# Moving output transposes behind the projection products, and the causal mask from TensorE to VectorE, in a two-layer hybrid decoder step

## The chip, the cores and the metric

The kernel runs on one core of a Trainium2 chip. The metric is device time in microseconds (us) of one launch. Engines are TensorE (PE in the profile, with its weight loads as PEld), VectorE (DVE), ScalarE (ACT), GpSimd (POOL) and SyncE (SP), which here only issues DMAs.

## The reference, cut to what matters

Two layers over a prompt of 1024 tokens and 8 sampled tokens with paged caches. Each layer projects the normalised input to a pooling part and to queries, keys and values of four attention heads; then comes an output projection and a gated convolution FFN. The part that the change touches is the prompt's causal differential attention, with two score maps (c = 0, 1) per head:

```
s = jnp.einsum('bqhcd,bkhcd->bhcqk', q, k).astype(F32) * (HEAD_DIM ** -0.5)
mask = k_pos[None, :] <= q_pos[:, None]
s = jnp.where(mask, s, -jnp.inf)
p = jax.nn.softmax(s, axis=-1)
a = p[:, :, 0] - lam * p[:, :, 1]
return jnp.einsum('bhqk,bkhe->bqhe', a.astype(v.dtype), v)
```

Each output row is then RMS-normalised and goes through the output projection. The sampled tokens attend to 1024 cached positions each, in 8 pages that are gathered by table.

## The kernel before, in words

Every engine has its own instruction list, written out by hand, and the lists meet in semaphores. Each of the 8 PSUM banks has a full and a free semaphore; whoever writes a bank next first waits until its last use is freed (`claim`).

A head (`it` counts the heads of both layers) runs in eight steps s = 0 to 7, one for each block of 128 query rows, in the order 7, 0, 6, 1, 5, 2, 4, 3: a step handles between 1 and 8 key blocks. Heads 0 to 2 of a layer are the ordinary ones; the last is `final` in the code and has the output projection as its filling. In an ordinary head's step s TensorE does the following, in this order.

- The scores of step s+1 (`scores`, two maps, in banks 2-3 and 4-5). The last block on the diagonal gets two more products per step: the identity times the causal mask, in bf16, accumulated on top (L691). Masked entries get 2^100; the sign is turned round, so a row's minimum is what the softmax subtracts.
- The transposes of the probabilities of step s (`turn_p`, L699, bank 6), between portions of the "fill": products of the next head's key, query and value projection (L575, or L592 for the values of the last head), in numbers given by `FILL`.
- The transpose of the normalised output of step s-1 (`turn_out`, L721, bank 6), then the rest of the fill.
- The weighted sum over the values (`weigh`, L710, bank 7) for step s.

VectorE takes the minima of the scores (`maxima`, L2282), normalises the output of step s-1 (`normalise`, L2308, which frees bank 7), and joins the two probability maps of step s+1 (`combine`, L2291 to L2298, which frees bank 4). In between it does the sampled tokens' work: eight key sums over cached pages per head (`k_sum`, L2323, spread over the steps by `KEYS_IN`), their minimum (`soft_minima`, L2339), its spreading (`soft_least`, L2344 and L2346, and `soft_shift`, L2352 to L2358), the sums and weights (`soft_sums`, `soft_weights`, L2371 to L2380), and the rotation of the next head's keys (`rope_k`, L2177 to L2186) and queries (`rope_q_parts`, L2180 and on). ScalarE takes the exponentials (`exps`, L1697 and L1700), copies the transposes out of PSUM (L1715, L1726), and takes the projections (L1634). GpSimd multiplies the cached keys by the query (`k_product`, L1445), finishes the output's root mean square (`rms`, L1417 and L1419), splits weights (L1399) and issues the page gathers (`load`, L1437).

The sampled tokens' chain crosses TensorE four times in a head: `turn_minima` (L740, step 4), `spread_minima` (L746 and L748, end of step 4; L748 waits for `soft_least`'s second result), `spread_sums` (L754, step 5) and `sample_values` (L766, halves in steps 5 and 7). The second half of `sample_values` lets GpSimd load the pages of the next head.

Of the kernel before, what the change touches and what calls it, by code (L numbers as in the profile page):

```python
# [12 lines left out]
ALU = mybir.AluOpType  # L13
# [47 lines left out]
def U_V(h):  # L61
# [17 lines left out]
             (1, 6)]  # L79
KEYS_IN = [(0, 1), (2, 3), (4, 5), (6, 7), (), (), (), ()]  # L80
AHEAD = [4, 0, 0, 0, 0, 0, 6, 0]
SLICE, SLICE_OUT = 3 * KC, 3 * (KC - 1)
assert sum(FILL) == 9 * SLICE and sum(FILL_OUT) + FILL_TAIL == KC * NT * SLICE_OUT
# [80 lines left out]
def hybrid_decoder_kernel(nc, x_prompt, x_sample, cache_k, cache_v, state_pool, state_conv, page_table, w_in, pool_w,  # L164
# [3 lines left out]
    with ExitStack() as ctx:  # L168
# [26 lines left out]
        par = sb("par", [P, DEPTH, P])  # L195
        mask = sb("mask", [P, 2, P], BF16)
        stat = sb("stat", [P, 2, 8])
# [16 lines left out]
        def area(at, width):  # L214
# [87 lines left out]
        q_spilled, q_spread = sem("q_spilled"), sem("q_spread")  # L302
        k_mul, k_red = sem("k_multiplied"), sem("k_reduced")
        att_bias, exp1_done, eps_done, att_sq, att_rms = (sem("att_bias"), sem("exp1_done"), sem("att_eps"),
                                                          sem("att_squares"), sem("att_rms"))
# [168 lines left out]
        def _(pe):  # L474
# [199 lines left out]
            def scores(it, s):  # L674
                i = ORDER[s]
                q, k = q_buf[it % 2], k_buf[it % 2]
                for c in range(2):
                    claim(pe, ("s", it, s, c), 2 + 2 * c)
                if s == 0:
                    pe.wait_ge(roped, it * 2 + 2)  # L680
                halves = [(2 + 2 * c, slice(c * HEAD_DIM, (c + 1) * HEAD_DIM)) for c in range(2)]
                for n, at in enumerate(range(0, i * P, 512)):
                    w = min(512, i * P - at)
                    for b, rows in halves:
                        pe.matmul(bank[:, b + n, 0:w], q[rows, i * P:(i + 1) * P], k[rows, at:at + w],  # L685
                                  start=True, stop=True)
                last = [bank[:, b + i // 4, (i % 4) * P:(i % 4 + 1) * P] for b, _ in halves]
                for c, (b, rows) in enumerate(halves):
                    pe.matmul(last[c], q[rows, i * P:(i + 1) * P], k[rows, i * P:(i + 1) * P], start=True, stop=False)
                for c, (b, rows) in enumerate(halves):  # L690
                    pe.matmul(last[c], mask[:, 0, :], mask[:, 1, :], start=False, stop=True  # L691
                              ).then_inc(bank_full[b], 1)
# [43 lines left out]

            def turn_minima(it):
                b = claim(pe, ("sm", it), 6)
                pe.wait_ge(soft_min_done, it + 1)
                pe.transpose(bank[0:16, b, 0:P], soft_min, ident).then_inc(bank_full[b], 1)  # L740
# [52 lines left out]
            for l in range(DEPTH):  # L793
# [59 lines left out]
                for h in range(N_HEADS):  # L853
# [12 lines left out]
                    for s in range(QT_N):  # L866
                        part = third(s, counts)
                        if s == 1:
                            for b in (3, 5):
                                idle(pe, b)  # L870
# [35 lines left out]
                        if s == 5:  # L906
                            spread_sums(it)
                        if s >= 1:
                            turn_out(it, s - 1)
                        elif h:  # L910
                            turn_out(it - 1, QT_N - 1)
# [9 lines left out]
                        if s == 4:  # L921
                            if final:
                                take(fill, 6)
                                left -= 6
                            some(3)
                            turn_minima(it)
                        if s == 5:
# [8 lines left out]
                        if s == 7:  # L936
# [6 lines left out]
                            sample_values(it, 1)  # L943
                        take(fill, left)
                        if s == 4:
                            spread_minima(it)
# [601 lines left out]
        def _(act):  # L1548
# [212 lines left out]
            for l in range(DEPTH):  # L1761
# [61 lines left out]
                for h in range(N_HEADS):  # L1823
                    it = l * N_HEADS + h
                    final = h == N_HEADS - 1
                    for s in range(QT_N):
# [22 lines left out]
                        if final and s == 0:  # L1849
                            chunk_high(l, 3)  # L1850
                        if s >= 1:
                            take_out(it, s - 1)
                        elif h:
                            take_out(it - 1, QT_N - 1)
# [22 lines left out]
                        if final:  # L1877
                            for n in slices_in(s, FILL_OUT, NT * SLICE_OUT):
                                split_hi(l, U_O + SLOTS + n)
                        else:  # L1880
                            for n in slices_in(s, FILL, SLICE, 1):
                                if h < N_HEADS - 2 or n < 7:
                                    (take_k, take_q, take_v)[n // NT](it + 1, n % NT)
                            if h == N_HEADS - 2 and s == 7:
                                take_v(it + 1, NT - 1)
                            if s in (3, 6):
                                split_hi(l, (U_K, U_Q)[s // 6](h + 2))
# [135 lines left out]
        def _(dve):  # L2023
# [17 lines left out]
            dve.wait_ge(table_in, 16)  # L2041
            step(dve.tensor_copy(mask[:, 0, :], ident))
            step(dve.tensor_copy(mask[:, 1, :], c_("causal")))
            step(dve.memset(nrs[:, :], 1.0))
# [233 lines left out]
            def maxima(it, s):  # L2278
                width = (ORDER[s] + 1) * P
                for c in range(2):  # L2280
                    b = full(dve, ("s", it, s, c))
                    dve.tensor_reduce(stat[:, s % 2, c:c + 1], flat(b)[:, 0:width], AX_X, ALU.min  # L2282
                                      ).then_inc(att_bias, 1)

            def combine(it, s):

# [9 lines left out]
                dve.scalar_tensor_tensor(out=pr, in0=flat(b)[:, 0:width], scalar=st[:, 7:8], in1=pr, op0=ALU.mult,  # L2296
                                         op1=ALU.add).then_inc(bank_free[b], 1)
                dve.tensor_scalar(st[:, 3:4], st[:, 4:5], VDIM * EPS, st[:, 4:5], ALU.mult, ALU.mult  # L2298
                                  ).then_inc(eps_done, 1)
# [93 lines left out]
            for l in range(DEPTH):  # L2393
# [19 lines left out]
                for h in range(N_HEADS):  # L2413
                    it = l * N_HEADS + h
                    final = h == N_HEADS - 1
                    for s in range(QT_N):
                        after = (it, s + 1) if s + 1 < QT_N else (it + 1, 0)
                        follows = s + 1 < QT_N or not final
                        if h == N_HEADS - 2 and s == 7:
                            chunk_low(l, 0)  # L2420
# [6 lines left out]
                        if s >= 1:  # L2427
                            normalise(it, s - 1)
                        elif h:
# [10 lines left out]
                        if follows:  # L2440
                            combine(*after)
                        if s == 0 and not final:
# [17 lines left out]
                        if s == 4:  # L2460
                            soft_least(it)
                            if not final:
                                rope_k(it + 1)
                            soft_shift(it)
                        if final:
# [196 lines left out]
```

## Time and profile before

| what | us |
|---|---|
| median of 3 runs (lowest to highest) | 2450.04 (2447.81 to 2450.25) |
| the profiled execution, its own time | 2449.71 |
| its span, first to last instruction | 2447.9 |
| TensorE busy in the span | 2386.4 (97%) |
| mean granted TensorE clock | 0.996 |

The profiled execution lies 0.33 us under the median, and 1.8 us of it lie outside the span. A busy TensorE is not one at its peak: matmuls overlap, so that one of 0.32 us starts every 0.16 us. The ordinary heads of layer 0 lie between about 124 and 340 us of the span, those of layer 1 between about 1330 and 1543 us.

### The profile page before, as it was taken

The page shows a single profiled execution, that of the slowest core. Times are in us where ns is not written, and L with a number is a line of the kernel's source. Part 1 is how long each engine was busy: PE and PEld are TensorE (multiplying, and loading weights), DVE is VectorE, ACT ScalarE, POOL GpSimd, SP SyncE. Part 2 cuts the span into 40 slices and gives each one's busy share as a digit, 9 for nine tenths or more (in the row PEclk, how much of TensorE's full clock was granted, in tenths as well). Part 3 has the DMA queues.
Part 4 walks back from the last instruction along what each step waited for, and adds up shares of the span by engine and source line. Part 5 has one row for each costly group of instructions (what it writes and reads, how often), then busy time and mean ns, then how long its engine had stood idle before and what let it go on. Part 6 is the DMA issues. An engine that isn't in the chain of part 4 may idle for free.

```text
span 2447.9 us, 39403 instructions
## 1 busy us (share of the span) xinstructions
PE 2386.4 (97%) x16242; PEld 2300.5 (94%) x16242; DVE 1251.9 (51%) x1732; ACT 723.7 (30%) x1414; POOL 815.4 (33%) x554
## 2 busy tenths in 40 slices
PE   8999989999999999999999999899999999999998
PEld 7988879999999999999998888799999999999998
DVE  7766565563344343434476666647444433433445
ACT  5244442532121121212333444425211222112122
POOL 2177745322222222222223667632321222222221
PEclk9999999999999999999999999999999999999999
DMA  4265553211111111111223556430111111111112
GB/s 161 99 199 183 186 188 112 70 52 52 43 43 51 43 51 44 34 51 51 68 70 126 191 163 208 168 112 27 61 40 47 51 51 43 51 43 43 51 43 73
DMA packets 78059, 210.86 MB, mean 86 GB/s; under 512 B 8236, under 2 KB 29508, under 8 KB 77682
## 3 DMA queue, kind: packets, MB, share of 16 engines
q1 hardware_dynamic: 58000, 141.03, 17.8%
q0 software_dynamic: 18496, 67.58, 8.3%
q8 instruction: 75, 1.23, 0.2%
q10 hardware_dynamic: 1458, 0.78, 0.1%
q14 instruction: 30, 0.25, 0.0%
HBM read 181.35 MB, written 20.01 MB: 82 GB/s over the span
## 4 chain that ended last, share of the span: by engine, by line
PE 79%; POOL 7%; DVE 6%; issue 4%; ACT 2%; DMA 1%; ACTq 0%; SPq 0%; POOLq 0%; DVEq 0%
PE bank L988 37%; PE bank L1014 18%; PE bank L575 7%; PE bank L623 5%; POOL arena L1445 3%; PE bank L1064 2%; POOL arena L1437 2%; POOL w_lo L1399 1%; PE bank L710 1%; DVE act_lo L2117 1%; PE bank L766 1%; PE bank L789 1%; PE bank L685 1%; DVE arena L2127 1%; PE bank L699 1%
## 5 line engine op out<-in xcount | busy, mean ns | idle before, releaser
L1528 POOL TENSOR_TENSOR w_lo<-w_raw,w_hi 128x1024 fp32r<-128x1024 f32 x120 | 311.3, 2602 | 1039.4 <-ACT w_hi L1916 1039.4
L988 PE MATMUL bank<-act_hi,w_hi 128*128 128x344 f32 x1968 | 418.7, 321 | 1.6 <-POOL w_lo L1528 1.6
L988 PE MATMUL bank<-act_hi,w_lo 128*128 128x344 f32 x1968 | 417.5, 320 | 0.0
L988 PE MATMUL bank<-act_lo,w_hi 128*128 128x344 f32 x1968 | 415.5, 319 | 0.0
L1916 ACT ACTIVATE w_hi<-w_raw 128x1024 fp32r<-128x1024 f32 x126 | 131.4, 1059 | 853.5 <-PE bank L988 616.8
L988 PEld LDWEIGHTS bank<-act_hi,w_hi 128*128 128x128 f32 x1968 | 331.1, 188 | 3.0 <-POOL w_lo L1528 2.2
L988 PEld LDWEIGHTS bank<-act_hi,w_lo 128*128 128x128 f32 x1968 | 333.0, 189 | 0.0
L988 PEld LDWEIGHTS bank<-act_lo,w_hi 128*128 128x128 f32 x1968 | 327.9, 188 | 0.0
L2537 DVE TENSOR_TENSOR resid<-bank,resid 128x1032 f32<-128x1032 f32 x160 | 197.1, 1232 | 200.8 <-PE bank L1014 200.8
L1399 POOL TENSOR_TENSOR w_lo<-w_raw,w_hi 128x1024 fp32r<-128x1024 f32 (+1 forms) x62 | 147.9, 2385 | 200.4 <-ACT w_hi L1575 171.1
L575 PE MATMUL bank<-act_hi,w_hi 128*128 128x344 f32 x640 | 213.4, 333 | 0.2 <-ACT arena L1751 0.2
L575 PE MATMUL bank<-act_hi,w_lo 128*128 128x344 f32 x640 | 210.8, 329 | 0.0
L575 PE MATMUL bank<-act_lo,w_hi 128*128 128x344 f32 x640 | 207.5, 324 | 0.0
L2506 DVE TENSOR_TENSOR arena<-bank,arena 128x688 f32<-128x688 f32 x42 | 36.7, 875 | 261.3 <-PE bank L988 261.3
L2527 DVE TENSOR_TENSOR arena<-bank,arena 128x1032 f32<-128x1032 f32 x42 | 51.8, 1233 | 230.7 <-PE bank L988 230.4
L1445 POOL TENSOR_TENSOR arena<-arena 128x1024 f32<-128x1024 f32 x64 | 150.8, 2383 | 5.5 <-DMA arena<-in_cache_k,idx 5.2
L2282 DVE TENSOR_REDUCE stat<-bank 128x1 f32<-128x128 f32 (+7 forms) x128 | 90.7, 750 | 76.1 <-PE bank L691 76.1
L575 PEld LDWEIGHTS bank<-act_hi,w_hi 128*128 128x128 f32 x640 | 121.8, 190 | 2.7 <-issue 0.9
L575 PEld LDWEIGHTS bank<-act_hi,w_lo 128*128 128x128 f32 x640 | 122.1, 191 | 2.4 <-issue 0.9
L575 PEld LDWEIGHTS bank<-act_lo,w_hi 128*128 128x128 f32 x640 | 121.7, 190 | 0.1
L1934 ACT ACTIVATE arena<-arena 128x1024 f32<-128x1024 f32 x44 | 46.7, 1062 | 206.7 <-DVE arena L2519 206.7
L623 PE MATMUL bank<-act_hi,w_hi 128*128 128x344 f32 x308 | 100.5, 326 | 2.0 <-DVE resid L2386 2.0
(281 smaller groups left out, 4530.3 us busy)
## 6 DMA issues: line engine op xcount, KB each, us to landing
w_raw<-in_w_up SPq DMA_DIRECT2D x88, 512.0 KB, 3.5
w_raw<-in_w_down SPq DMA_DIRECT2D x44, 512.0 KB, 3.4
w_raw<-in_w_in SPq DMA_DIRECT2D x32, 512.0 KB, 4.5
out<-arena SPq DMA_DIRECT2D x22, 512.0 KB, 3.9
arena<-arena SPq DMA_DIRECT2D x64, 129.0 KB, 2.4
w_raw<-in_w_out SPq DMA_DIRECT2D x16, 448.0 KB, 5.2
mix_spill<-arena SPq DMA_DIRECT2D x12, 516.0 KB, 3.5
arena<-in_x_prompt SPq DMA_DIRECT2D x8, 512.0 KB, 10.6
```

The costliest lines, as they stand in the source:

```text
L575: ins = pe.matmul(bank[:, b, 0:TW], w_of(w, l, n, k), x[:, k, cols(t)], start=(k == 0 and m == 0), stop=(k == KC - 1 and m == 2))
L623: ins = pe.matmul(bank[:, b, 0:TW], w_of(w, l, U_O + m, c), x[:, c, cols(t)], start=(c == 0 and a == 0), stop=(c == KC - 2 and a == 2))
L988: ins = pe.matmul(grp(u[0])[:, t, :], w_of(w, l, n, k), x[:, k, cols(t)], start=(k == 0 and n_ == 0), stop=(k == KC - 1 and n_ == 2))
L1014: ins = pe.matmul(grp(u[0])[:, t, :], w_of(w, l, n, m), x[:, cols(t)], start=(begins and n_ == 0), stop=(ends and n_ == 2))
L1064: ins = pe.matmul(pair(l, u[0])[:, a, :], w_of(w, l, n, m), x[:, tile_of(i)], start=(not last and n_ == 0), stop=(last and n_ == 2))
L1399: pool.tensor_tensor(w_lo[:, slot, 0:width], w_raw[:, r % SLOTS, 0:width], w_hi[:, slot, 0:width].bitcast(F32), ALU.subtract).then_inc(w_l ...
L1445: pool.tensor_tensor(kp, kp, q_row, ALU.mult).then_inc(k_mul, 1)
L1528: pool.tensor_tensor(w_lo[:, slot, :], w_raw[:, r % SLOTS, 0:1024], w_hi[:, slot, :].bitcast(F32), ALU.subtract).then_inc(w_lo_done, 1)
L1916: act.activation(w_hi[:, slot_of(l, U_FFN + j), :], w_raw[:, r % SLOTS, 0:1024], ACT.Copy).then_inc(w_hi_done, 1)
L2282: dve.tensor_reduce(stat[:, s % 2, c:c + 1], flat(b)[:, 0:width], AX_X, ALU.min).then_inc(att_bias, 1)
L2527: dve.tensor_tensor(tiles(gate), grp(u[0]), tiles(gate), ALU.mult).then_inc(fg_free[u[0]], 1)
L2537: dve.tensor_tensor(tiles(resid[:, m, :]), grp(u[0]), tiles(resid[:, m, :]), ALU.add).then_inc(fg_free[u[0]], 1)
```

## The change: what it does

Masks: the two mask products of each step go. Instead VectorE adds the mask (128x128, bf16) to the diagonal block of each score map in PSUM, and each minimum waits for its add (`masked`). This is in all 64 steps of the eight heads.

Order in ordinary heads alone: in steps 1 to 4 `turn_out` stands behind the whole fill, right before `weigh` (in step 4 in bank 3, before `spread_minima`), and ScalarE's copy of it moves with it. In step 7 three more fill products stand ahead of it. `turn_minima` uses bank 5 in place of 6. On VectorE `normalise` stands first in step 7, and behind `combine` in step 1; in step 4 `soft_shift` stands ahead of `rope_k`; key sum 5 moves from step 2 to step 3.

```diff
-KEYS_IN = [(0, 1), (2, 3), (4, 5), (6, 7), (), (), (), ()]
+KEYS_IN = [(0, 1), (2, 3), (4,), (5, 6, 7), (), (), (), ()]
+LATE = (1, 2, 3, 4)
...
-                    pe.matmul(last[c], q[rows, i * P:(i + 1) * P], k[rows, i * P:(i + 1) * P], start=True, stop=False)
-                for c, (b, rows) in enumerate(halves):
-                    pe.matmul(last[c], mask[:, 0, :], mask[:, 1, :], start=False, stop=True
+                    pe.matmul(last[c], q[rows, i * P:(i + 1) * P], k[rows, i * P:(i + 1) * P], start=True, stop=True
                               ).then_inc(bank_full[b], 1)
...
-                        if s == 1:
+                        if s == 1 or (s == 5 and not final):
                             for b in (3, 5):
                                 idle(pe, b)
...
+                        late = not final and s in LATE
+                        if s == 7:
+                            some(3)
                         if s >= 1:
-                            turn_out(it, s - 1)
+                            if not late:
+                                turn_out(it, s - 1)
...
-                            turn_minima(it)
+                            turn_minima(it, 6 if final else 5)
...
                         take(fill, left)
+                        if late:
+                            turn_out(it, s - 1, 3 if s == 4 else 6)
...
+                    last = flat(b)[:, width - P:width]
+                    dve.tensor_tensor(last, last, mask[:, :], ALU.add).then_inc(masked, 1)
+                for c in range(2):
+                    dve.wait_ge(masked, (it * QT_N + s) * 2 + c + 1)
...
+                        ahead, behind = s == QT_N - 1 and not final, s == 1 and not final
+                        if ahead:
+                            normalise(it, s - 1)
...
                         if s >= 1:
-                            normalise(it, s - 1)
+                            if not ahead and not behind:
+                                normalise(it, s - 1)
...
                         if follows:
-                            combine(*after)
+                            combine(*after, not behind)
+                        if behind:
+                            normalise(it, s - 1)
+                            scale_eps(*after)
...
                             soft_least(it)
+                            soft_shift(it)
                             if not final:
                                 rope_k(it + 1)
-                            soft_shift(it)
```

`scale_eps` is the last instruction of `combine`, L2298, made a function. ScalarE's list has `take_out` behind its projection copies in the same four steps.

## Rows read from the trace of the kernel before

**Rows 1.** The page's first section: busy us (share of the span) x instructions.
```profile
PE 2386.4 (97%) x16242; PEld 2300.5 (94%) x16242; DVE 1251.9 (51%) x1732; ACT 723.7 (30%) x1414; POOL 815.4 (33%) x554
```

**Rows 2.** Waits of TensorE, ordinary heads of layer 0: total, times, longest.
```profile
PE bank L721 <- DVE arena L2308: 6.2, 7, 2.6
PE bank L699 <- DVE arena L2358: 2.3, 3, 0.8
```

**Rows 3.** The same waits in the ordinary heads of layer 1.
```profile
PE bank L721 <- DVE arena L2308: 6.0, 6, 2.6
PE bank L699 <- DVE arena L2358: 2.2, 3, 0.7
```

**Rows 4.** Timeline of TensorE, head 1 of layer 0, steps 3 to 5: start us, us, instruction.
```profile
226.78 0.30 PE L721 MATMUL bank<-con,arena 128*128 128x128 f32 x1 [0.95 <-DVE arena L2308]
...
230.21 0.28 PE L691 MATMUL bank<-mask 128*128 128x128 bf16 x2
230.33 0.61 PE L699 MATMUL bank<-con,arena 128*128 128x128 f32 x4
...
235.42 0.39 PE L748 MATMUL bank<-arena,con 16*128 16x16 f32 x2
...
239.59 0.55 PE L699 MATMUL bank<-con,arena 128*128 128x128 f32 x3 [0.75 <-DVE arena L2358]
...
245.90 0.29 PE L766 MATMUL bank<-arena 128*1 128x128 f32 x4
```

**Rows 5.** Timeline of POOL, the same head: its first page load and the third root mean square.
```profile
193.46 1.00 POOL L1437 DMA_INDIRECT arena<-in_cache_k,idx  x1 [4.73 <-PE bank L766]
...
225.68 0.57 POOL L1419 TENSOR_TENSOR stat<-stat,con 128x1 f32<-128x1 f32 x1
```

**Rows 6.** Timeline of VectorE, the same head, steps 2 to 5.
```profile
223.13 1.22 DVE L2323 TENSOR_REDUCE parts_b<-arena 128x16 f32<-128x1024 f32 x1 [1.11 <-POOL arena L1445]
...
226.29 0.35 DVE L2308 TENSOR_SCALAR arena<-bank,stat 128x128 f32<-128x128 f32 x1 [0.21 <-POOL stat L1419]
227.23 0.17 DVE L2291 RECIPROCAL stat<-stat 128x1 f32<-128x1 f32 x1 [0.59 <-ACT bank L1700]
...
228.79 2.34 DVE L2323 TENSOR_REDUCE parts_b<-arena 128x16 f32<-128x1024 f32 x2
...
231.37 1.01 DVE L2282 TENSOR_REDUCE stat<-bank 128x1 f32<-128x384 f32 x2
...
234.93 0.22 DVE L2346 TENSOR_SCALAR arena<-con,arena 16x16 f32<-16x16 f32 x1
235.07 1.21 DVE L2177 TENSOR_TENSOR arena<-arena,con 128x1032 f32<-128x1032 f32 x1
...
238.62 0.17 DVE L2352 COPY arena<-bank 128x16 f32<-128x16 f32 x1
...
239.44 1.55 DVE L2282 TENSOR_REDUCE stat<-bank 128x1 f32<-128x640 f32 x2
...
244.54 0.24 DVE L2374 TENSOR_TENSOR bank<-arena,bank 128x72 f32<-128x72 f32 x1
...
245.03 0.23 DVE L2378 TENSOR_TENSOR arena<-arena,bank 128x72 f32<-128x72 f32 x1
```

**Rows 7.** Busy time by stretch, as the column line says.
```profile
core 0: us, PE busy (x) PEld busy (x) DVE busy (x) ACT busy (x) POOL busy (x), PEclk, DMA share, GB/s
193.40:226.30 32.90, 32.26 (x235) 28.90 (x233) 18.12 (x33) 13.68 (x42) 30.14 (x26) 1.00 0.69 224
226.30:245.30 19.00, 17.62 (x121) 15.49 (x121) 16.30 (x39) 9.59 (x26) 10.17 (x10) 1.00 0.52 151
331.80:334.30 2.50, 0.00 (x0) 0.00 (x0) 2.50 (x4) 1.45 (x3) 0.00 (x0) 1.00 0.52 200
335.00:338.40 3.40, 3.40 (x51) 2.29 (x53) 2.13 (x5) 2.12 (x6) 0.00 (x0) 0.50 0.00 0
```

**Rows 8.** Timeline of ScalarE, step 7 of head 0.
```profile
190.80 0.37 ACT L1726 ACTIVATE arena<-bank,par 128x128 f32<-128x128 f32 x1
```

More of the change, by code:

```diff
@@ L195, in hybrid_decoder_kernel @@
         par = sb("par", [P, DEPTH, P])
-        mask = sb("mask", [P, 2, P], BF16)
+        mask = sb("mask", [P, P], BF16)
         stat = sb("stat", [P, 2, 8])
@@ L303, in hybrid_decoder_kernel @@
         k_mul, k_red = sem("k_multiplied"), sem("k_reduced")
+        masked = sem("masked")
         att_bias, exp1_done, eps_done, att_sq, att_rms = (sem("att_bias"), sem("exp1_done"), sem("att_eps"),
@@ L735, in small_v, with turn_minima @@
                 pe.transpose(bank[0:8, b, 0:P], v_T[:, SEQ:T], ident).then_inc(bank_full[b], 1)
-            def turn_minima(it):
-                b = claim(pe, ("sm", it), 6)
+            def turn_minima(it, b):
+                claim(pe, ("sm", it), b)
                 pe.wait_ge(soft_min_done, it + 1)
@@ L1850, in _ @@
                             chunk_high(l, 3)
+                        late = not final and s in LATE
                         if s >= 1:
-                            take_out(it, s - 1)
+                            if not late:
+                                take_out(it, s - 1)
                         elif h:
@@ L1885, in _ @@
                                 take_v(it + 1, NT - 1)
+                            if late:
+                                take_out(it, s - 1)
                             if s in (3, 6):
@@ L2041, in _ @@
             dve.wait_ge(table_in, 16)
-            step(dve.tensor_copy(mask[:, 0, :], ident))
-            step(dve.tensor_copy(mask[:, 1, :], c_("causal")))
+            step(dve.tensor_copy(mask[:, :], c_("causal")))
             step(dve.memset(nrs[:, :], 1.0))
@@ L2281, in maxima, with combine @@
                     b = full(dve, ("s", it, s, c))
+                    last = flat(b)[:, width - P:width]
+                    dve.tensor_tensor(last, last, mask[:, :], ALU.add).then_inc(masked, 1)
+                for c in range(2):
+                    dve.wait_ge(masked, (it * QT_N + s) * 2 + c + 1)
+                    b = USE["s", it, s, c][0]
                     dve.tensor_reduce(stat[:, s % 2, c:c + 1], flat(b)[:, 0:width], AX_X, ALU.min
                                       ).then_inc(att_bias, 1)
-            def combine(it, s):
+            def combine(it, s, then=True):
                 width = (ORDER[s] + 1) * P
@@ L2297, in combine, with scale_eps @@
                                          op1=ALU.add).then_inc(bank_free[b], 1)
+                if then:
+                    scale_eps(it, s)
+            def scale_eps(it, s):
+                st = stat[:, s % 2, :]
                 dve.tensor_scalar(st[:, 3:4], st[:, 4:5], VDIM * EPS, st[:, 4:5], ALU.mult, ALU.mult
```

## The prediction

> **What bounds the kernel now.** I read the page's engine shares first: TensorE is busy for 97% of the span, every other engine for about half or less [rows 1]. So a microsecond counts only if it leaves TensorE's own list, or one of its waits. Next the waits of TensorE. In the six ordinary heads two of them are large, and the change aims at both: L721 (`turn_out`) waits for `normalise`, 6.2 and 6.0 us a layer, and L699 (`turn_p` of step 5) waits for `soft_shift`, 2.3 and 2.2 us [rows 2, 3]. The longest L721 wait of a layer, 2.6 us, is step 7 of head 2.
>
> Then I followed one head by timelines, to see who sets these waits. Head 1 of layer 0 begins for GpSimd when the second half of `sample_values` lets it load pages, at 193.46; its third root mean square ends at 225.68 + 0.57 = 226.25 [rows 5], and `normalise` of step 3 follows at 226.29 [rows 6]. In these 32.9 us GpSimd is busy for 30.1 [rows 7], the rest being short gaps between page loads, so nothing that TensorE does in between brings 226.29 forward. From there to the sampled tokens' weights (226.3 to 245.3) VectorE is busy for 16.3 of 19.0 us [rows 7]. TensorE's part of this circle is to answer at L748 and then to start L766, which leads to the next head's loads. The head's period is therefore a circle through GpSimd, VectorE and TensorE, and TensorE has little time left over in it, but VectorE hardly more. I write N for the start of `normalise` in step 3 (226.29). Before, L748 starts at N + 9.13 and L766 at N + 19.61 [rows 4]; `soft_least` has ended at 234.93 + 0.22, N + 8.86, and the weights at 245.03 + 0.23, N + 18.97 [rows 6]. So VectorE is ahead of TensorE by 0.27 and 0.64 us at the two meeting points.
>
> **What the change takes out.** Masks: between the start of L691 and the next L699 lie 230.33 - 230.21 = 0.12 us [rows 4]; 64 steps make 7.7 us. L721: 12.2 us idle less the two 2.6 us of step 7 leaves 7.0, the waits of steps 1 to 4 for the most part. L699: 4.5 us, all of them. A wait costs some 0.15 us more than its idle time, since a matmul's modelled duration overlaps the next; I leave that as spare. Together 19 us: if nothing took its place, 2449.7 - 19 = 2430.5 us.
>
> **What it adds.** Two adds per step in front of the minima. No row shows a VectorE add of 128 columns onto PSUM. Below it lies the 72-column product into PSUM, 0.24 us, whose successor was dispatched before it ended; above it the 128-column `normalise` out of PSUM, 0.35 us [rows 6]. In series a pair is at least 0.3 (two of 0.24 that overlap) and at most 0.8 (two of 0.35 with a handoff). I take 0.45, nearer to the 72-column row, since the two adds are independent and overlap. A rule speaks against making two small instructions out of what TensorE did in 0.12: the Trainium skill, VectorE: DVE Perf Modes, section on the TRN2 errata, gives VectorE a fixed cost per instruction, 120 cycles for a PSUM source plus one per element at 0.96 GHz, and its tier table holds `tensor_tensor` on PSUM at one element per cycle, bf16 or not. An estimate from that page is 248 / 0.96 = 258 ns an add, 0.52 us a pair in series; with it the sum below would end 0.8 us later. The rows agree in kind: 0.24 us for 72 columns is mostly fixed cost.
>
> Where the adds cost nothing: in steps 0, 1, 2 and 6 VectorE or the score bank has time in hand. `scale_eps` and `normalise` in step 1 are only reordered, and GpSimd's next use of them is behind its 7 us of products. `turn_minima` in bank 5 and ScalarE's later copies of the output hide behind `weigh` and the scores; without that cover each would cost its 0.37 us [rows 8].
>
> **The circle after the change,** in N. In step 3 the exponentials no longer stand behind key sum 5 (223.13, 1.22 us), so `combine` need not wait 0.59 us for ScalarE and starts behind `normalise`, about N + 0.30 in place of 227.23 (N + 0.94). From its start to the key sums are 228.79 - 227.23 = 1.56 us: N + 1.86. Now there are three key sums in place of two, 3 x 1.17 = 3.51, and 0.24 for the sampled minimum (231.37 - 228.79 - 2.34): N + 5.61. Then the adds, 0.45: the minima start at N + 6.06, before at 231.37, N + 5.08. From there to the end of `soft_least` are 235.15 - 231.37 = 3.78 us: N + 9.84 in place of N + 8.86 [rows 6]. So L748 cannot start before N + 9.9. Without waits TensorE would be there at about 235.42 - 1.1 (the wait at 226.78) - 0.5 (masks) = 233.8, N + 7.5. It waits for some 2.3 us: here the gain at `turn_out` is given back.
>
> What is queued behind: `soft_shift` now stands ahead of `rope_k` and needs L748's 0.39 us. So VectorE, which rotated keys during this time before, stands idle until N + 10.3; then 239.44 - 238.62 = 0.82 for `soft_shift` (N + 11.1), 238.62 - 235.07 = 3.55 for `rope_k` (N + 14.7), 0.45 for the adds (N + 15.1; before N + 13.15), and from the minima to the weights 245.26 - 239.44 = 5.82, of which some 0.2 was a late ScalarE: N + 20.7 to 20.9. L766 starts at about N + 20.8 in place of N + 19.61, which is 1.2 us later, while `turn_p` of step 5 has lost its wait in vain. From L766 to the next L766 TensorE and ScalarE set the pace. Masks shorten that by 0.12 in step 6 and 0.12 in step 7, and the trigger of GpSimd's loads comes 0.12 earlier. In step 7 the moved `turn_out` gives nothing else: the next L766 needs bank 6, which ScalarE frees only behind the exponentials (190.80 + 0.37) [rows 8], moved or not. Net per ordinary head 1.2 - 0.36, from 0.6 (ScalarE's 0.2 counted as gained) to 0.9. I take 0.6, since the 0.27 us by which L748 lagged was no wait of VectorE's.
>
> **The sum.** Six ordinary heads x 0.6 = +3.6. Final heads have only the masks: 16 x 0.12 = 1.9, of which I count six steps of eight, as the first two wait for loads: -1.4. Step 7 of head 2, 2.6 us a layer: its `normalise` comes early, but then L766 waits for the exponentials, which stand behind the same chunk work: 0. Sum +2.2: 2449.7 + 2.2 = 2451.9, I say 2452, which is 0.08% over the median of 2450.04.
>
> **Rivals.** (a) VectorE does not bind: L748 and L766 find their inputs ready. Then the 19 us come, 2430.5; half of it, where VectorE keeps up in step 4 but not in step 5, gives about 2440. For it: VectorE has 2.7 us of idle time in the 19.0. Against it: 1.17 of key sum and twice 0.45 of adds go into just this stretch, and the idle time lies behind ScalarE's exponentials and TensorE's answer, where it can't be used. It decides if `soft_least` ends by N + 7.5.
>
> (b) Slower by the clock. In step 7 of head 2 TensorE stands idle for 2.5 us (331.8 to 334.3), and soon after, from 335.0 to 338.4, its granted clock is 0.50, the level of 1.2 GHz [rows 7]. The change makes a pause of 2.3 us at L748 in each ordinary head. If the clock falls after each, 3.4 us at half clock lose up to 1.7 us, six times 10 us: 2462; if after half of them 2457. Against it: layer 1 has the same pause of 2.6 us [rows 3], and the clock has a mean of 0.996, so not every pause does it. The Trainium skill, TensorE: Matmul & The Clock Gate, Part 1, says the same: the clock is halved after idleness, and where its window falls varies from run to run.
>
> (c) The adds at their dear bound: 0.35 more, twice a head, six heads: +4.2, 2456.
>
> **Chances.** The forecast 0.48, with a range of its own from 2448 to 2456, the bounds of the adds (-0.15 and +0.35 a pair) in it. Rival (a) in full 0.07, in half 0.18. Rivals (b) and (c) together 0.27. A measurement of this kernel can tell about 0.2%, 4.9 us, from no change. Below 2445: 0.25, all of (a). Above 2455: 0.25, most of (b) and (c). Within: 0.50. The range reaches from a little below half of (a), 2438, to the full price of (b), 2461.
>
> **What the changed profile would show.** Right: no L691; L721 waits for `normalise` nearly gone in steps 1 to 4; new TensorE idle time of about 2 us at L748 released by L2346, and some at L766 released by L2378; L699 no longer waiting for L2358; an add of about 0.3 us; VectorE without a gap from `normalise` to the weights; heads of about 71.2 us. Wrong: L748 without a wait, heads of 69 us or less, adds much under 0.2 us, or further stretches at half clock.

## The result, and the profile after

The changed kernel takes 2463.26 us (median of 6 runs, 2459.56 to 2466.53), the kernel before 2448.03 beside it (6 runs, 2445.57 to 2450.25): a ratio of 1.0054, interval 1.0044 to 1.0065. It is slower by half a per cent, and 2.3 us above 2461, the upper end of the range that was forecast. The profiled execution took 2460.51 us, with a span of 2458.7, which is 10.8 us more than before. It lies 2.8 us under the median of after, and that of before (2449.71) 1.7 us over its median: of the 15.2 us between the medians, 4.4 us stand in neither trace.

First the engine shares of the page of after. TensorE ran 128 matmuls fewer than in [rows 1] and is no less busy; VectorE has 25 us more.

```profile
PE 2386.8 (97%) x16114; PEld 2300.7 (94%) x16114; DVE 1276.9 (52%) x1859; ACT 724.6 (29%) x1414; POOL 825.1 (34%) x554
```

Then the waits of TensorE in the ordinary heads of layer 0 of after (total, times, longest). The L721 waits shrank from 6.2 to 1.4 us and those of `turn_p` for `soft_shift` are gone [rows 2], as intended. In their place stand four others: L748 for `soft_least` (L2366), L664 (the second transpose of the rotated keys) for the weights (L2398), L746, and the second L766 for bank 6, which ScalarE's copy of the output frees (0.7 us in the kernel before). Layer 1 shows the same: 4.7 us at L766, 3.2 at L748, 1.5 at L664.

```profile
PE bank L766 <- ACT arena L1732: 4.7, 3, 3.0
PE bank L748 <- DVE arena L2366: 3.7, 3, 1.5
PE bank L664 <- DVE arena L2398: 1.7, 3, 1.1
PE bank L721 <- DVE arena L2328: 1.4, 1, 1.4
PE bank L746 <- ACT arena L1721: 0.8, 2, 0.4
```

The timeline of VectorE of after, head 1 of layer 0 (start us, us, instruction, idle time ahead of it), answers to [rows 6]:

```profile
226.95 0.35 DVE L2328 TENSOR_SCALAR arena<-bank,stat 128x128 f32<-128x128 f32 x1 [2.10 <-POOL stat L1425]
227.22 0.15 DVE L2305 RECIPROCAL stat<-stat 128x1 f32<-128x1 f32 x1
...
228.78 3.46 DVE L2343 TENSOR_REDUCE parts_b<-arena 128x16 f32<-128x1024 f32 x3
...
232.49 0.49 DVE L2292 TENSOR_TENSOR bank<-bank,mask 128x128 f32<-128x128 f32 x2
232.88 1.01 DVE L2296 TENSOR_REDUCE stat<-bank 128x1 f32<-128x384 f32 x2
...
236.26 0.22 DVE L2366 TENSOR_SCALAR arena<-con,arena 16x16 f32<-16x16 f32 x1
237.18 0.17 DVE L2372 COPY arena<-bank 128x16 f32<-128x16 f32 x1 [0.70 <-PE bank L748]
...
238.02 1.22 DVE L2186 TENSOR_TENSOR arena<-arena,con 128x1032 f32<-128x1032 f32 x1
...
241.57 0.49 DVE L2292 TENSOR_TENSOR bank<-bank,mask 128x128 f32<-128x128 f32 x2
...
247.25 0.23 DVE L2398 TENSOR_TENSOR arena<-arena,bank 128x72 f32<-128x72 f32 x1
```

With N = 226.95 the reader can lay it beside the prediction's chain: `combine` at N + 0.27 (forecast 0.30), key sums at 1.83 (1.86), minima at 5.93 (6.06), `soft_least` ended at 9.53 (9.84), `soft_shift` at 10.23 (10.3), rotation at 11.07 (11.1), weights ended at 20.53 (20.7 to 20.9). VectorE did what was forecast, a little sooner. And TensorE, in the timeline of the same head:

```profile
236.54 0.60 PE L748 MATMUL bank<-arena,con 16*128 16x16 f32 x2 [1.12 <-DVE arena L2366]
...
247.53 0.66 PE L664 MATMUL bank<-con,arena 128*128 128x128 f32 x4 [0.43 <-DVE arena L2398]
248.12 0.29 PE L766 MATMUL bank<-arena 128*1 128x128 f32 x4
```

L766 starts at N + 21.17, not at N + 20.8: it follows the end of the weights by 0.64 us, as it did before (245.26 to 245.90, [rows 4, 6]). The same 0.64 us lie between the two in all six ordinary heads of both kernels.

Last, the granted clock of after in the 3.4 us behind L748, for heads 1 and 2 of both layers (columns as in [rows 7]). It is 0.50, the level of 1.2 GHz, four times; in the heads 0, whose pause is not lengthened by a wait at L746, it stayed at 1.00.

```profile
236.50:239.90 3.40, 3.36 (x14) 3.13 (x14) 2.62 (x6) 0.32 (x1) 0.00 (x0) 0.50 0.45 164
311.60:315.00 3.40, 3.40 (x15) 3.10 (x16) 3.19 (x7) 0.69 (x3) 0.02 (x1) 0.50 0.26 105
1448.20:1451.60 3.40, 3.40 (x14) 2.90 (x16) 3.26 (x7) 0.69 (x3) 0.19 (x1) 0.50 0.36 140
1519.90:1523.30 3.40, 3.40 (x16) 3.14 (x17) 3.10 (x6) 0.68 (x3) 0.00 (x0) 0.50 0.54 198
```

To compare kernels I split the time at two instructions, by their start in each timeline: N (`normalise` of step 3) and the second half's first L766. **Stretch A** is from N to the second L766 in an ordinary head, VectorE's and TensorE's part of the circle; **stretch B** is from there to N of the next head, GpSimd's part. The sum of A over six ordinary heads is 218.2 us before (219.7 in a second trace of it), and 225.9 after: +7.0 against the mean. The six stretches B before heads 1 to 3 of both layers are 247.1 (246.7) and 251.2: +4.4. From N to the second L766 the two final heads take 123.3 us both before and after. What is left of the 10.8 is -0.6. A falls into two parts: up to the first L766 it grew by 9.2 us in sum, from there to the second L766 it shrank by 2.2.

### The profile page after: what moved, and what is told of

Its sections match the earlier page's. It is cut to its first block, busy times and chain, and to the rows that moved or that the text cites. A ratio compares the mean times of both kernels' runs of the same rounds, so it can differ in the third digit from the quotient of the medians.

```text
span 2458.7 us, 39280 instructions
## 1 busy us (share of the span) xinstructions
PE 2386.8 (97%) x16114; PEld 2300.7 (94%) x16114; DVE 1276.9 (52%) x1859; ACT 724.6 (29%) x1414; POOL 825.1 (34%) x554
## 4 chain that ended last, share of the span: by engine, by line
PE 75%; DVE 8%; POOL 8%; issue 5%; ACT 2%; DMA 1%; ACTq 0%; POOLq 0%; SPq 0%; DVEq 0%
PE bank L994 37%; PE bank L1020 18%; PE bank L577 5%; PE bank L625 5%; POOL arena L1451 4%; PE bank L1070 2%; POOL arena L1443 2%; POOL w_lo L1405 1%; DVE act_lo L2126 1%; PE bank L766 1%; PE bank L710 1%; DVE parts_b L2343 1%; PE bank L789 1%; DVE arena L2136 1%; DVE arena L2310 1%
## 5 line engine op out<-in xcount | busy, mean ns | idle before, releaser
L1020 PE MATMUL bank<-last_lo,w_hi 128*128 128x344 f32 x480 | 102.0, 322 | 0.0
```

The lines of the kernel that those rows point to most:

```text
L1020: ins = pe.matmul(grp(u[0])[:, t, :], w_of(w, l, n, m), x[:, cols(t)], start=(begins and n_ == 0), stop=(ends and n_ == 2))
```

## The experiments

Two theories at the outset. The circle: the time is in stretch A, because VectorE's part got longer. The clock: it is in the new falls behind L748. Each ratio below is to the kernel before, run on the same chip.

**Masks alone.** The kernel before, with VectorE adding the masks:

```diff
-                for c, (b, rows) in enumerate(halves):
-                    pe.matmul(last[c], mask[:, 0, :], mask[:, 1, :], start=False, stop=True
...
+                    dve.tensor_tensor(last, last, mask[:, :], ALU.add).then_inc(masked, 1)
```

> The kernel before, with nothing but the masks moved: VectorE adds them in PSUM, and every order stays as it was. Circle theory (an ordinary head's period is set by the loop from the second half of the sampled values through GpSimd, VectorE and TensorE, and VectorE's part of it got longer): the pair of adds costs 0.41 us ahead of the minima (the profile after) twice a head; at L748 VectorE was ahead by 0.27 us and at the sampled values by 0.64 us before, so the sampled values start some 0.6 us later than their 19.61 us behind the third normalise, less 0.2 us of masks behind them: +0.4 us in six heads, about +2.5 us, 2450 to 2452 where before has 2448. Clock theory (the falls at the new L748 pauses are what cost): no pause of over 0.5 us appears at L748, no fall there, and the masks' 7.7 us count: 2440 to 2444.

2458.18 us, ratio 1.0037 (1.0024 to 1.0051): slower than either theory allowed. The sum of A is 223.4, +4.5 where the circle theory had some 2.5: right in sign, not in size. One thing it had missed shows in the timeline of VectorE of this kernel, head 1 of layer 0:

```profile
226.49 0.35 DVE L2311 TENSOR_SCALAR arena<-bank,stat 128x128 f32<-128x128 f32 x1
227.84 0.17 DVE L2294 RECIPROCAL stat<-stat 128x1 f32<-128x1 f32 x1 [1.00 <-ACT bank L1699]
```

The idle time ahead of `combine` is 1.00 us, before it was 0.59 [rows 6]: the adds of the step before have delayed ScalarE's exponentials. So they act twice ahead of L748, which starts at N + 9.94 here. L720 (`turn_out`), whose waits the change wanted to remove, waits 8.6 and 8.0 us a layer in place of 6.2 and 6.0. Stretches B make +1.7; the remaining 2.3 us of the trace lie outside both and stay unexplained.

**Order alone.** The kernel after with the mask matmuls back:

```diff
+                for c, (b, rows) in enumerate(halves):
+                    pe.matmul(last[c], mask[:, 0, :], mask[:, 1, :], start=False, stop=True
...
-                    dve.tensor_tensor(last, last, mask[:, :], ALU.add).then_inc(masked, 1)
```

> The kernel after with the masks back on TensorE: all of the changed order, no adds. Circle theory: of the 1.5 us by which the sampled values start later in an ordinary head (mean of the profile after), the two pairs of adds made 0.8; 0.6 to 0.7 stay, and 0.12 in each of 64 steps of TensorE's products is hidden in ordinary heads: +4 us, 2451 to 2454. Clock theory: the pause ahead of L748 is shorter by 0.4 + 0.12 us only, so the clock still falls there in heads 1 and 2 of both layers, at up to 1.7 us each, and the masks cost 7.7 us again: 2462 to 2468.

2454.52 us, 1.0020 (1.0010 to 1.0030), half a microsecond above the circle theory's range. That it is so close is partly luck: the theory put all of the loss into A, and in this trace A grew by 2.4 us and B by 3.5. From L748 to L766 it takes 10.97 us in four heads and 11.2 in the two where the clock fell behind L748 (heads 1), before 10.46.

**The circle as before.** The kernel after without its two edits of VectorE's order:

```diff
-KEYS_IN = [(0, 1), (2, 3), (4,), (5, 6, 7), (), (), (), ()]
+KEYS_IN = [(0, 1), (2, 3), (4, 5), (6, 7), (), (), (), ()]
...
                             soft_least(it)
-                            soft_shift(it)
                             if not final:
                                 rope_k(it + 1)
+                            soft_shift(it)
```

> The kernel after with key sum 5 back in step 2 and soft_shift back behind the keys' rotation: of the order, only the late output transposes and the reordered normalises of steps 1 and 7 are left, and VectorE has the masks. Circle theory: VectorE's circle is that of the kernel with masks alone, +0.4 us a head: 2450 to 2452. Clock theory: TensorE arrives at L748 about 1.6 us earlier than before and waits there some 1.8 us, so the clock falls in the same four places: 2454 to 2460.

2457.67 us, 1.0033 (1.0021 to 1.0046). The time is in the clock theory's range, but not for its reason: the clock fell behind none of the six L748 (three times it fell 1 to 3 us behind N). The sum of A is 220.6, only +1.6; stretches B have 252.4, +5.5. A second place of loss, then, outside the circle's VectorE part.

**The pause filled.** After, with the output transpose of step 4 done 13 times over:

```diff
+                    for _ in range(again):
+                        pe.transpose(bank[:, b, 0:P], o_norm, ident)
...
-                            turn_out(it, s - 1, 3 if s == 4 else 6)
+                            turn_out(it, s - 1, 3 if s == 4 else 6, 12 if s == 4 else 0)
```

> The kernel after with the output transpose of step 4 of ordinary heads done 13 times over into the same bank (the last one counts), so that TensorE is at work for about 1.6 us of its pause ahead of L748; no wait and no other instruction changes, and L748 should start where it did. Clock theory: the granted clock stays at 1.00 behind L748 in heads 1 and 2 of both layers, and 4 x up to 1.7 us come back: 2456 to 2459 where after has 2463. Circle theory: the clock stays at 1.00 too, but the sampled values wait for VectorE's weights anyway: 2461 to 2464, and 11.4 us from L748 to the sampled values as in the profile after.

2460.25 us, 1.0047 (1.0034 to 1.0061), which overlaps the interval of after. The windows behind L748 in heads 1 and 2 of layer 0 of this kernel (columns as in [rows 7]) show the clock at 1.00:

```profile
237.30:240.70 3.40, 3.35 (x24) 2.61 (x25) 2.82 (x6) 0.69 (x3) 0.94 (x1) 1.00 0.51 195
312.00:315.40 3.40, 3.40 (x27) 2.69 (x27) 3.27 (x6) 0.98 (x4) 1.52 (x2) 1.00 0.19 69
```

The same 3.4 us hold 24 and 27 matmuls here, where after had 14 and 15. Yet the sum of A is 225.9, to a tenth that of after: from L748 to L766 it is 11.37 us with the clock up, and 11.40 to 11.58 in after's four heads with the clock down: TensorE would only have waited for the weights. In these four heads stretch A is 152.5 us in after and 151.6 here, so the falls cost some 0.9 us together, not up to 1.7 each; the two traces of the kernel before differ by 1.5 us in the sum of A, so even 0.9 is within their scatter. The clock theory falls as the account of the loss.

**Late transposes alone.** After without masks on VectorE, and without the two edits of VectorE's order. The main parts of what is left, as a diff to before:

```diff
+                        if late:
+                            turn_out(it, s - 1, 3 if s == 4 else 6)
...
+                        if ahead:
+                            normalise(it, s - 1)
```

> The kernel after with the masks back on TensorE, key sum 5 back in step 2 and soft_shift back behind the keys' rotation: of the change only the late output transposes and the reordered normalises of steps 1 and 7 are left. The L721 waits of steps 1 to 4 (about 7 us) go. Circle theory: the sampled values start where VectorE lets them, at 19.4 to 19.6 us behind the third normalise (19.61 before), so nothing comes of the 7 us: 2446 to 2449 where before has 2448.9. Theory that a wait of TensorE removed is time won: 2442.

2447.10 us, 0.9996 (0.9987 to 1.0005). The L721 waits are gone from the list (they were 12.2 us), and the time is that of before. The idle time did not leave; it moved. These are waits of TensorE in layer 0 of this kernel: the second L766 (here L767) for bank 6, and L748 (here L749) for `soft_least`.

```profile
PE bank L767 <- ACT arena L1733: 4.2, 3, 2.5
...
PE bank L749 <- DVE arena L2363: 1.0, 2, 0.5
```

Layer 1 has 4.2 and 1.3 us; before had 0.7 a layer at the former and none at the latter. So what TensorE saves early in a head it waits for again where the circle closes: the waits at L721 were no cost of their own.

**Short circle,** the first attempt to gain from it, on the kernel before:

```diff
+                        if s == 3 and not final:
+                            k_sum(it, 6)
+                        if s == 5 and not final:
+                            soft_weights(it)
                         if follows:
                             combine(*after)
...
+                                sample_values(it, 0)
                                 some(3)
                                 turn_k(it + 1, 0, 6)
+                                turn_k(it + 1, 1, 7)
```

> The kernel before, its masks and output transposes untouched, with the circle made shorter in ordinary heads. Step 3: key sum 6 stands ahead of combine, in the 0.59 us in which VectorE waits for ScalarE. Step 5: the sums go to TensorE ahead of the second portion of products, the weights stand ahead of combine (in its 0.87 us wait for ScalarE), and the sampled values stand ahead of the transposes of the rotated keys. Circle theory: VectorE's weights come 0.6 + 1.7 us earlier, the sampled values start 1.8 to 2.3 us earlier than 19.61 us behind the third normalise; TensorE's own list then sets the pace, since it has about 2 to 3 us of waits to lose in an ordinary head: 1 to 2 us in each of six heads, 2437 to 2443. If the period is TensorE's list and not the circle: 2447 to 2451.

2476.98 us, 1.0120 (1.0104 to 1.0135). A clear miss. From L748 to the first L766 it now takes 8.7 us, 1.7 less, as forecast; but from there to the second one up to 24.7 in place of 15.9. The timeline of ScalarE in head 1 of layer 0 names the cause:

```profile
255.37 0.46 ACT L1638 ACTIVATE arena<-bank 128x344 f32<-128x344 f32 x1 [6.81 <-DMA out<-arena]
```

The transposed keys are copied later, so their store starts at 248.64 in place of 246.69, and ScalarE's next projection copy, which waits for that store, idles 6.81 us (1.86 in the kernel before), with the exponentials queued behind it. The later start is only 2 us of that: from its start to ScalarE's copy the store took 6.7 us in place of 3.3, and why it took longer is not shown.

**`soft_shift` alone,** a single profiled run, on the kernel before:

```diff
+                            soft_shift(it)
                             if not final:
                                 rope_k(it + 1)
-                            soft_shift(it)
```

> The kernel before with one edit: soft_shift ahead of the keys' rotation. Circle theory: VectorE stands idle for the answer of L748 in place of rotating keys during it; from L748 to the sampled values 10.9 to 11.0 us where before has 10.46, as in the run with the order alone, and L699 of step 5 no longer waits: 2450 to 2454. Theory that the L699 wait removed (4.5 us) is time won: 2445.

2451.80 us in one run beside 2448.53. From L748 to L766 10.97 or 10.98 us in all six heads: this one edit costs the circle 0.5 us a head, and L699's wait of 4.5 us, which it removes, comes back as 6.4 us at L662 (the keys' transpose), released by the weights.

**Before again,** a second trace of the unchanged kernel.

> The kernel before, unchanged, for a second trace. From the second half of the sampled values to the third normalise of the next ordinary head (GpSimd's stretch) before took 35.07, 36.28, 35.24 and 35.71 us, mean 35.6; the five traces since have means of 35.8 to 36.5. If the landing of the page gathers varies by itself: four values between 35.0 and 37.4 with a mean up to 36.5. If the changed kernels make it later: four values under 36.3, mean 35.4 to 35.7.

2449.68 us. The four stretches are 35.32, 36.43, 35.06 and 34.99, mean 35.45: as in the first trace. Over all traces the sum of the six stretches B is 248.6 to 252.4 (mean 250.8) in the six where VectorE adds the masks, and 246.5 to 250.4 (mean 248.1) in the eight where TensorE does. What differs between before and after is how long GpSimd's products wait for gathered pages. The clearest case is ahead of head 1 of layer 1, in the timelines of GpSimd of before and of after:

```profile
1404.10 9.35 POOL L1445 TENSOR_TENSOR arena<-arena 128x1024 f32<-128x1024 f32 x4 [0.38 <-DMA arena<-in_cache_k,idx]
...
1411.27 9.39 POOL L1451 TENSOR_TENSOR arena<-arena 128x1024 f32<-128x1024 f32 x4 [1.58 <-DMA arena<-in_cache_k,idx]
```

But such waits come and go in the unchanged kernel too. Ahead of head 2 of layer 0 the last product before N waits in after and, nearly as long, in this second trace of before, where the first trace had no wait:

```profile
298.07 2.41 POOL L1451 TENSOR_TENSOR arena<-arena 128x1024 f32<-128x1024 f32 x1 [1.11 <-DMA arena<-in_cache_k,idx]
...
294.42 2.38 POOL L1445 TENSOR_TENSOR arena<-arena 128x1024 f32<-128x1024 f32 x1 [0.93 <-DMA arena<-in_cache_k,idx]
```

The two ranges of B overlap. That the adds make the gathers land later is not shown, and the runs don't settle what does.

**Early second half.** If the circle sets the period, it can be cut where TensorE closes it. In step 7 of ordinary heads the second half of the sampled values goes into bank 7 and ahead of the output transpose, on three kernels:

```diff
                         if s == 7:
+                            if not final:
+                                sample_values(it, 1, 7)
                             some(3)
...
-                                small_k(it + 1, 7)
-                                some(left - 2)
+                                some(left)
+                                small_k(it + 1, 6)
...
+                        if s == 7 and not final:
+                            take_values(it, 1)
```

> The kernel after, whole, with one edit in step 7 of ordinary heads: the second half of the sampled values stands behind the second portion of products, in bank 7, ahead of the output transpose, and ScalarE's copy of it ahead of that of the output; the sampled tokens' key transpose takes bank 6. So the next head's gathers, the query's broadcast and a weight load are let go about 2 us earlier. Circle theory: heads 1 and 2 of both layers begin GpSimd's stretch 2.2 us earlier each, TensorE's waits at L748 and for bank 6 in step 7 go, 1.5 to 2.2 us in four heads: 2454 to 2458 where after has 2463. If TensorE's own list sets the pace: 2461 to 2464.

> The same edit on the kernel with the late output transposes alone (masks on TensorE, key sum 5 and soft_shift where before has them), which took 2447.1. Circle theory: VectorE's circle has time in hand there, so that all of it counts until TensorE's list binds: 1.5 to 2 us in four heads, 2439 to 2442. TensorE's list: 2445 to 2448.

> The same edit with late output transposes and the masks on VectorE (key sum 5 and soft_shift where before has them), which took 2457.7 without it. Circle theory: 2450 to 2453; the masks still lose, since steps 4 and 5 of a head's VectorE list are as full as they were. If the early second half takes the circle off the path, the 0.12 us of masks in each step of TensorE's list count instead and it is faster than the kernel with masks on TensorE: 2435 to 2439.

On after: 2443.43 us, 0.9980 (0.9971 to 0.9989). With late transposes alone: 2434.16, 0.9944 (0.9931 to 0.9958). With these and the masks on VectorE: 2439.85, 0.9963 (0.9951 to 0.9975). By the ratios to the kernel before, the edit gives 18 us on after, 13 with late transposes alone and 17 on the third. On after I had forecast 5 to 9: from the first L766 to the second it takes 13.7 us in place of 15.8 in heads 0 and 1, and 14.5 in place of 18 in heads 2, and I had counted four heads where all six lead to another. Two rows of this kernel, from the timelines of TensorE and GpSimd in step 7 of head 0 of layer 0, ...

```profile
189.43 1.93 PE L766 MATMUL bank<-arena 128*1 128x128 f32 x64
...
191.67 1.00 POOL L1445 DMA_INDIRECT arena<-in_cache_k,idx  x1 [2.58 <-PE bank L766]
```

... and the same two of after:

```profile
191.97 1.93 PE L766 MATMUL bank<-arena 128*1 128x128 f32 x64 [0.83 <-ACT arena L1732]
...
194.21 1.00 POOL L1443 DMA_INDIRECT arena<-in_cache_k,idx  x1 [4.66 <-PE bank L766]
```

GpSimd's first gather starts 2.54 us earlier, by as much as L766. TensorE still waits 3.7 us at L748 in layer 0, as in after; it is the period around it that shrank. The masks lose 5.7 us against TensorE's in this pair too (2439.85 and 2434.16), though here the intervals overlap a little.

**Early second half without late transposes,** from the second of the three:

```diff
-LATE = (1, 2, 3, 4)
+LATE = ()
...
-                        ahead, behind = s == QT_N - 1 and not final, s == 1 and not final
+                        ahead, behind = s == QT_N - 1 and not final, False
```

> The early second half of the sampled values without the late output transposes: masks on TensorE, the output transposes of steps 1 to 4 and normalise of step 1 where before has them; of the change only normalise standing first in step 7 is left, which frees bank 7. It tells what the late transposes are worth once the circle is shorter. If the circle still sets the period: as with the late transposes, 2433 to 2437. If TensorE's list now sets it: its L721 waits of steps 1 to 4, up to 7 us, count at last, and it is slower than with them, 2438 to 2441.

2435.12 us, 0.9944 (0.9930 to 0.9958): no difference. Not only `normalise` of step 7 is left of the change here: the three products ahead of `turn_out` in step 7 and bank 5 for `turn_minima` are too. The waits of `turn_out` for `normalise` (here L722), before 6.2 and 6.0 us a layer, are these in layer 0 and layer 1 of this kernel:

```profile
PE bank L722 <- DVE arena L2330: 2.2, 3, 1.8
...
PE bank L722 <- DVE arena L2330: 0.2, 1, 0.2
```

Of the 12.2 us of before, 6.3 stood in step 7. They are gone, since there `normalise` comes first and more products and L766 stand ahead of `turn_out`. Those of steps 1 to 4 shrank from 6.0 to 2.4 by themselves. So the run shows that most of these waits go with a shorter circle, and that there were only 2.4 us left for late transposes to win, which the intervals can't resolve.

## Why the prediction was wrong, point by point

- **The mechanism was right in the main.** The circle through GpSimd, VectorE and TensorE sets the period of the ordinary heads. The change removed 9.6 us of waits at L721 and 4.5 at L699; in their place stand 6.9 us at L748, 3.2 at the transpose of the rotated keys (L664) and 9.4 at the second L766 (1.4 before). The run with late transposes alone shows that removed waits come back where the circle closes; the early second half shows that starting the next round earlier is worth 13 to 18 us.
- **The first step that failed** is the reading of [rows 4, 6] that VectorE is ahead of TensorE by 0.64 us at the sampled values, and with it "L766 starts at about N + 20.8". No slack was there. The second transpose of the rotated keys goes into bank 7, which the weights free; it takes 0.59 us, and then comes L766. One row of before, which the prediction does not use, shows it in the timeline of TensorE, 0.06 us behind the weights' end:

```profile
245.32 0.65 PE L662 MATMUL bank<-con,arena 128*128 128x128 f32 x4
```

  In after L766 starts 1.3 to 1.8 us later in N than before, not 1.2, although VectorE's weights came 0.2 to 0.4 us sooner than forecast in head 1. Behind L766 the heads gave back 2.2 us in sum, which is the 0.36 us a head of the forecast, but by luck: the run with the order alone has 1.9 us of it with the masks still on TensorE. The net per ordinary head, which I put at 0.6 us (+3.6 in six), was 1.2 (+7.0).
- **The second step that failed, and in the trace the larger one,** is that GpSimd's stretch was read from one head, with 30.1 of 32.9 us busy, and then counted as rigid: the sum has no term for it. It grew by 4.4 us in six heads, by pages that landed later. The same trace of before would have warned. These are GpSimd's first products of heads 1 and 2 of layer 0, with their waits for a page:

```profile
200.18 9.37 POOL L1445 TENSOR_TENSOR arena<-arena 128x1024 f32<-128x1024 f32 x4 [0.31 <-DMA arena<-in_cache_k,idx]
...
271.99 9.37 POOL L1445 TENSOR_TENSOR arena<-arena 128x1024 f32<-128x1024 f32 x4 [1.51 <-DMA arena<-in_cache_k,idx]
```

  Over all traces the kernels with the adds have 2.7 us more in B on average; the cause stays open.
- **A smaller term.** Final heads were to give 1.4 us back; from N to the second L766 they take as long as before, so the masks were off the path there.
- **Sum as it came:** +7.0 + 4.4 + 0 - 0.6 = 10.8 us in the profiled execution, against +2.2. The 4.4 us more by which the medians differ are explained by no trace.
- **What the profile was to show.** The waits at L721 and L699 went as described. New ones came at L748, of 1.0 to 1.5 us each and not 2. The wait for the weights stands at L664 and not at L766. Heads of 71.2 us did not come: from second L766 to second L766 head 1 of layer 0 takes 71.9 us, that of layer 1 74.0. One sign of being wrong came, the further stretches at half clock.
- **The adds** cost 0.49 us for an overlapping pair, and the minima start 0.39 us behind the first; the estimate was 0.45. So rival (c) did not come; only the place was missed, since in the order of before the adds act twice ahead of L748 (masks alone). The estimate from the Trainium skill, VectorE: DVE Perf Modes, section on the TRN2 errata, was 0.26 us an add and 0.52 a pair in series; the trace has 0.29 and 0.49, so the page is a little low for one add, and its pair comes out close because the two overlap.
- **Rival (a)** did not come: L748 waits in all six heads.
- **Rival (b)** came in its sign and not in its price. The clock fell at L748 in four of six heads, yet the filled pause holds it up and gains 0.9 us in those heads. So the time is near (b)'s 2462 by luck. The medians of after and of the filled pause differ by 3 us, and their intervals overlap.

## What to carry to other kernels

An idle time of the busiest engine is worth removing only where it is a cause; if the engine stands in a loop with others, ask which instruction lets the next round begin, and move that one: one edit there turned this change from 0.5% slower to 0.2% faster, and without the change's masks and VectorE order gave 0.56%. Before a gap between two engines' rows is called slack, look at what the later engine did in it, and which buffer that needed. A transfer that another engine waits for moves with whatever is reordered ahead of it (the short circle's key store).

## What the runs showed of the hardware

- A fall of the clock cost little where TensorE next waited for another engine: in after four stretches at 0.50 changed the time from L748 to L766 by 0.03 to 0.21 us each. The clock fell after 2.3 us in which TensorE had done only L721 and L746 (234.2 to 236.5 in head 1), and not behind the heads 0, where 1.6 and 1.2 us lay between the last product and L748.
- Two independent adds of 128 columns onto PSUM overlap on VectorE: 0.29 us one (masks alone, at 231.98), 0.49 the pair.
- The four gathers of an ordinary head are issued at the same spacing in every run, yet GpSimd's first product of the head started 6.4 to 8.2 us behind the first of them, and in the kernel before alone 6.6 to 7.9.
